# Splitting weight blocks three instead of two ahead of TensorE in a two-layer attention encoder

**Profile.** The page is one execution under the profiler, slowest core; times in us unless marked ns, Lnnn a source line. Parts: engine busy times, 40 slices in busy tenths (PEclk is TensorE's granted clock), DMA queues, the critical chain, the costliest instruction groups (busy, mean ns, idle before and its releaser), DMA issues.

```text
span 2822.3 us, 37751 instructions
## 1 busy us (share of the span) xinstructions
PE 2801.1 (99%) x12681; PEld 2331.5 (83%) x12681; DVE 1688.1 (60%) x2102; ACT 1347.4 (48%) x1653; POOL 16.4 (1%) x14
## 2 busy tenths in 40 slices
PE   9999999999999999999999999999999999999998
PEld 7888888888888888888888888888888888888886
DVE  7666766546546555466665556666655666665554
ACT  5455555445444454444444445555544455543333
POOL 0000000000000000000000000000000000000000
PEclk9999999999999999999999999999999999999999
DMA  9677777777767767677777767777777767686665
GB/s 331 208 214 232 219 222 226 221 222 228 234 206 221 224 213 243 191 254 255 252 239 220 223 212 218 230 233 224 220 222 205 234 217 234 213 307 195 193 193 180
DMA packets 355379, 637.17 MB, mean 226 GB/s; under 512 B 25136, under 2 KB 78896, under 8 KB 355248
## 3 DMA queue, kind: packets, MB, share of 16 engines
q1 hardware_dynamic: 341280, 593.52, 67.9%
q10 hardware_dynamic: 13968, 41.95, 4.1%
HBM read 585.56 MB, written 49.81 MB: 225 GB/s over the span
## 4 chain that ended last, share of the span: by engine, by line
PE 98%; DMA 1%; DVE 0%; issue 0%; ACT 0%; SPq 0%; POOLq 0%; POOL 0%; DVEq 0%; ACTq 0%
PE proj L1086 32%; PE proj L1087 32%; PE proj L1088 32%; PE o_ps L1087 1%; PE o_ps L1086 1%; PE o_ps L1088 1%; PE sc_ps L1088 1%; PE sc_ps L1087 1%; PE sc_ps L1086 1%; DMA raw<-in_w_out_c 0%; DMA xT<-in_x_cols 0%; DVE w_lo L745 0%; DVE w_lo L781 0%; DVE x_fin L1079 0%; ACT w_hi L622 0%
## 5 line engine op out<-in xcount | busy, mean ns | idle before, releaser
L745 DVE TENSOR_TENSOR w_lo<-raw,w_hi 128x1024 fp32r<-128x1024 f32 x990 | 1208.7, 1221 | 873.1 <-ACT w_hi L622 867.0
L622 ACT ACTIVATE w_hi<-raw 128x1024 fp32r<-128x1024 f32 x990 | 1049.8, 1060 | 1167.9 <-PE proj L1088 1113.1
L1086 PE MATMUL proj<-w_hi,h_hi 128*128 128x512 f32 x2940 | 1145.6, 390 | 6.6 <-DVE w_lo L781 4.4
L1087 PE MATMUL proj<-w_lo,h_hi 128*128 128x512 f32 x2940 | 1144.9, 389 | 0.0
L1088 PE MATMUL proj<-w_hi,h_lo 128*128 128x512 f32 x2940 | 1144.2, 389 | 0.0
L1086 PEld LDWEIGHTS proj<-w_hi,h_hi 128*128 128x128 f32 x2940 | 552.4, 188 | 118.8 <-DVE w_lo L781 4.8
L1088 PEld LDWEIGHTS proj<-w_hi,h_lo 128*128 128x128 f32 x2940 | 552.2, 188 | 115.3
L1087 PEld LDWEIGHTS proj<-w_lo,h_hi 128*128 128x128 f32 x2940 | 552.5, 188 | 110.4
L1086 PE MATMUL proj<-w_hi,y_hi 128*128 128x512 f32 x1024 | 399.2, 390 | 0.0
L1087 PE MATMUL proj<-w_lo,y_hi 128*128 128x512 f32 x1024 | 399.1, 390 | 0.0
L1088 PE MATMUL proj<-w_hi,y_lo 128*128 128x512 f32 x1024 | 398.8, 389 | 0.0
(11 more groups left out here) (115 smaller groups left out, 970.5 us busy)
## 6 DMA issues: line engine op xcount, KB each, us to landing
raw<-in_w_in_ab SPq DMA_DIRECT2D x415, 512.0 KB, 4.5
raw<-in_w_in_c SPq DMA_DIRECT2D x320, 512.0 KB, 4.4
raw<-in_w_out_ab SPq DMA_DIRECT2D x128, 512.0 KB, 4.1
raw<-in_w_out_c SPq DMA_DIRECT2D x128, 512.0 KB, 4.3
head_turn<-head_stage SPq DMA_DIRECT2D x256, 96.0 KB, 1.9
head_land<-head_turn ACTq DMA_DIRECT2D x64, 384.0 KB, 5.4
landing<-group_turn ACTq DMA_DIRECT2D x31, 512.0 KB, 5.5
group_turn<-q_stage SPq DMA_DIRECT2D x64, 128.0 KB, 3.3
```

Of the source, the lines that this page charges most:

```text
L622: nc.scalar.activation(w_hi[:, slot], raw[:, slot], ACT.Copy).then_inc(hi_ready, 1)
L745: nc.vector.tensor_tensor(w_lo[:, slot], raw[:, slot], w_hi[:, slot].bitcast(F32), ALU.subtract) \
L1086: nc.tensor.matmul(dst, hi, r_hi, start=start, stop=False)
L1087: nc.tensor.matmul(dst, hi, r_lo, start=False, stop=False)
```

**Old kernel.**

| what | before |
|---|---|
| time, median of 3 runs | 2820.12 us (2819.06 to 2820.56) |
| time of the profiled execution | 2824.13 us |
| span of the profiled execution | 2822.3 us |
| mean granted TensorE clock | 0.998 |
| TensorE matmul, busy | 2801.1 us (99%) |
| VectorE, busy | 1688.1 us (60%) |
| ScalarE, busy | 1347.4 us (48%) |
| DMA, mean | 226 GB/s |

**Reference program.**

```python
for layer in range(DEPTH):                      # DEPTH = 2
    h = rms_norm(x, norm_w[layer])
    if layer % 2 == 0:
        z = h @ w_in_ab[e]                      # q, k, v of A and of B, gate
        ...
        oa = global_gqa(qa, ka, va)             # 16 heads, 4 key/value heads
        ob = neighbourhood_attention(...)       # 16 heads, learned bias
        y = jnp.concatenate([oa, ob], axis=-1) * jax.nn.silu(gate)
        x = x + y @ w_out_ab[e]
    else:
        z = h @ w_in_c[o]
        ...
        oc = window_gqa_sink(...)               # 32 heads, 8 key/value heads, ALiBi mask
        x = x + (oc * jax.nn.silu(gate)) @ w_out_c[o]
return rms_norm(x, final_norm_w)
```

**Modification.** The split ahead of TensorE grows from two to three blocks, on ScalarE and VectorE, for the weights and, in the first pair, for the input. One more block is split ahead of the loop. SyncE's stores of turned tiles come one block later in its order. The ring keeps four slots, and the offsets of the attention's parts within the steps (`TO_...`) stay.

```diff
-AHEAD = 2
+AHEAD = 3
...
-SP_LEAD = 5
+SP_LEAD = 6
...
-FIRST_AHEAD = 2
+FIRST_AHEAD = 3
...
             nc.scalar.activation(w_hi[:, 1], raw[:, 1], ACT.Copy).then_inc(hi_ready, 1)
+            first_x(2)
+            act.wait_ge(raw_loaded[2], 16)
+            nc.scalar.activation(w_hi[:, 2], raw[:, 2], ACT.Copy).then_inc(hi_ready, 1)
...
             nc.vector.tensor_tensor(w_lo[:, 1], raw[:, 1], w_hi[:, 1].bitcast(F32), ALU.subtract) \
                 .then_inc(lo_ready, 1)
+            first_x(2)
+            dve.wait_ge(hi_ready, 3)
+            nc.vector.tensor_tensor(w_lo[:, 2], raw[:, 2], w_hi[:, 2].bitcast(F32), ALU.subtract) \
+                .then_inc(lo_ready, 1)
```

**Estimate beforehand.** The prediction took TensorE, through its projection matmuls, to bound the kernel. It summed 2820 + 15 (C, B and A delays) - 4 (sooner weight loads) to about 2831 us, range 2819 to 2843.

**Effect.** Change in run time: +0.49%.

The kernel after takes 2834.55 us (median of four, 2832.97 to 2837.47), the kernel before 2819.59 us in the same comparison: ratio 1.0049, 95% interval 1.0037 to 1.0061. That is 15.0 us more by the medians; the ratio alone gives 13.8 us, with its interval 10.4 to 17.2 us.

The account below looks back on a forecast made before the run.

Parts of the forecast that it names:

- TensorE as the bound: Whole kernel: TensorE's projection matmuls are 95.0% of the chain of waits, 2.70 us a weight block.
- weight blocks are ready no earlier: Weight ring: in both versions the split of block m waits until block m-4 has left, so halves come no earlier.
- followed the split of the block two ahead of that step: Attention work of step b: moves from behind the split of block b+2 to b+3, 2.70 us later against TensorE.
- 1.87 us later, against 1.4 us of slack: VectorE between C heads: mask starts 1.87 us later, while the low half had 1.4 us before TensorE's values product.
- 0.47 us for each of 24 C heads: Values product in C: TensorE waits about 0.47 us for three heads in each of eight batches, 11.3 us.
- 2 us on B: The 12 such B heads, whose chain is one small operation shorter: estimated cost 2 us.
- 2 us on A for the rotary steps: Attention A, where the rotary steps delay VectorE: estimated cost 2 us.
- 4 us back: Weight loads start sooner around a head; the single wait and slow matmuls can go, together some 4 us.
- the one long wait of before: TensorE at the values product: the single 2.4 us wait, which sooner weight loads can remove.
- the slow matmuls behind it: TensorE behind the single values product wait: matmuls of 0.43 us each, which could go with that wait.
- The sum: Whole kernel: 2820 + 15 - 4, about 2831 us.

**Why the prediction was right, and where its terms were off.**

The main cause: splitting three blocks ahead delays all the attention work that stands behind the split, on ScalarE and VectorE, by one block, and TensorE's product of the turned probabilities with the values (the values product) did not move with it. It needs the low half of these probabilities, which VectorE writes behind the split and behind the mask and maximum of the next head. TensorE then started 33 of the 64 values products late, with 17.0 us lost in all against 2.7 us before. Moving the low half ahead of the next head's mask on VectorE gave 2822.55 us, ratio to before 1.0001 (0.9992 to 1.0011); moving the values product one block later instead gave 2818.11 us, ratio 0.9989 (0.9980 to 0.9999). In the kernel before, that same move of the low half gave 2819.31 us, ratio 0.9991 (0.9981 to 1.0000).

Below, A and B are the two attentions of the first layer, C that of the second; a batch is four heads that share a pair of column groups.

- The forecast took TensorE as the bound and said that weight blocks are ready no earlier, since the ring of four slots, not the order of steps, holds the split back. Right for the usual block: its low half was ready 5.5 us ahead of TensorE before and 5.6 us after (medians), and ScalarE's split of it began 0.47 us behind the start of the last matmul on the block four earlier in both. About a third of the blocks were ready sooner by more than 0.5 us.
- It said that VectorE's attention work of a step followed the split of the block two ahead of that step, and now three. In the kernel, VectorE does a step's attention work ahead of that step's own split, so it is one and two; on ScalarE it is two and three. The shift of one block, which is all that the sum uses, is the same.
- It said that VectorE would reach the mask behind its split rather than behind the scores, 1.87 us later, against 1.4 us of slack. Right: the mask started 0.24 us behind the split in the trace after, where it had waited 1.09 us for scores before. Counted from the place of the values product, it came 1.77 us later, and the low half, which had ended 1.35 us ahead of the product, ended 0.42 us too late. The values product started at 1833.19 in the trace before, against 1833.24 estimated.
- It put the cost at 0.47 us for each of 24 C heads, 11.3 us. The gap ahead of the values product grew by 0.47 to 0.56 us in 18 of them, and by 0.25 us in four. The term was somewhat too small, by what it left out: the product started 0.13 us behind the end of the low half, and its second matmul was 0.10 us late as well. Without two heads of the last batch, which waited for transfers, C lost 12.4 us.
- It put 2 us on B: 1.8 us measured, in 9 of 12 heads. Of this, 1.2 us in eight heads are the deadline; 0.6 us are one head whose high half waited 2.58 us for its load from DRAM. It put 2 us on A for the rotary steps: none. In the trace after, the four rotary products took 1.43 us together and A has no mask; the low half ended at 242.10 us, 0.65 us ahead of its reader. That term had no row behind it.
- It gave 4 us back: halves finished sooner would start the weight loads sooner, and the one long wait of before would go, with the slow matmuls behind it. This is the term that it had most wrong, in its size and in its reason. The load did start sooner: 15.5 us ahead of the place of that values product instead of 10.9 us, and it took 4.67 us instead of 8.54. But what moved it was SyncE's order. With the stores of turned tiles five steps behind VectorE's step (`SP_LEAD`) the load stood behind a head's stores, with six it stands ahead of them. With three ahead and the stores left at five steps it stayed behind them, and the gap there was 4.54 us; with two ahead and only the stores later, ScalarE waited for it no longer. Over that batch, ScalarE's longest wait for a weight load was 6.1 us in each of the three kernels with five steps, and at most 1.7 us in the four with six. And less came back than was counted. The gap shrank from 2.80 to 1.62 us and the 1.5 us of slow matmuls went, but the first head of that batch now waited for its load from DRAM (3.50 us on ScalarE), and the next for its round trip there (5.17 us out, 6.63 us back), a gap of 1.50 us. In lost time that is 2.7 + 1.5 us before and 1.5 + 1.4 us after: 1.3 us came back.
- The sum was 2831 us, 11 us up; measured are 2834.55 us, 15.0 us up. The terms as the trace has them are 12.4 + 1.8 + 0 - 1.3 = 12.9 us, against the 12.6 us by which the two traces differ behind their openings. So the direction and the cause were right. That the sum came so near is in part luck: 2 us counted for A that did not come stand against 2.7 us too many given back. 2.4 us between executions stay unlocated.
- The forecast did not treat the later stores by themselves. With three ahead and the stores left at five steps the kernel took 2842.08 us; with two ahead and only the stores later, 2823.54 us. With three ahead they save 5 to 7 us; they are not the cause of the loss.

A wait of half a microsecond on TensorE is lost in full here, because the projection matmuls behind the values product did not pass it. The Trainium skill, "PSUM — Partial Sum Buffer", section "Engine vs sequencer instructions", says that matmuls start and complete in program order; the trace agrees: six projection matmuls of the same block stood ready behind the gap of 0.78 us and started only after the product.

**What to carry to other kernels.**

When a producer's place in the order of steps is moved, list every reader whose step is fixed by its own constant, and compare the shift (here one block, 2.7 us, less the wait of 1.09 us for the scores that it saves, plus the 0.24 us that pass behind a split) with the slack read from the timeline. Here a shift of 1.8 us against 1.35 us of slack decided. Two repairs took the loss back: to hurry the producer (2822.55 us) or to move the reader along (2818.11 us, where VectorE then waited 2.16 us for the product and had the time). Their intervals overlap, so these runs do not say which is better. Idle time that vanishes on one engine (the 1.09 us behind the scores) was here the sign that its work now started too late for another. And a gain should be traced to its own line of the change: the weight load that came sooner did so by the later stores, not by the third block.

**What the runs showed of the hardware.**

After the gap of 2.80 us on TensorE in the last C batch, in the trace before, the granted clock was 0.59 of 2.4 GHz over 4.2 us, that is the 1.2 GHz level for most of it, and eight matmuls started 0.38 to 0.43 us apart; after gaps of 1.62 and 1.50 us, in the trace after, it stayed at full. The windows of the two traces (stretch, length, busy us and instructions of each engine, granted clock, DMA share, GB/s), before, then after:

```profile
2480.20:2484.40 4.20, 4.15 (x14) 3.47 (x15) 4.02 (x9) 2.53 (x7) 0.00 (x0) 0.59 1.03 395
```

```profile
2488.50:2492.70 4.20, 4.12 (x21) 3.56 (x22) 3.26 (x10) 3.52 (x8) 0.00 (x0) 1.00 1.04 399
2507.70:2511.90 4.20, 4.14 (x21) 3.58 (x22) 3.84 (x10) 2.91 (x8) 0.00 (x0) 1.00 0.89 311
```

The slow matmuls cost 1.5 us in the trace before. In the run with three ahead and the stores left at five steps, the clock fell to the same level behind a gap of 4.54 us at that head (0.50 from 2498.05 to 2501.40 us); with two ahead and only the stores later, it stayed at 1.00 behind 2.29 us. Why weight loads take some 9 us there (8.54 us before and 9.09 us after, of two different blocks), where 4.2 us is the median of their kind in the trace after, was not tried; all transfers together moved 395 to 399 GB/s in the two windows at that head, against a mean of 226 GB/s before.
